# Seven block products for eight in a decoder's gate and up projections

## The edit

The first four pairs of a layer are computed as before. Of the others, each pair is a 2x2 block product: the weights' rows are gate and up, their columns the two halves of the 1,024 features, the activations' columns the two token halves. It is computed by the form of Strassen's method with seven products of 4 chunks each, in place of eight. The scale `rstd` is put into the activation blocks ahead. VectorE and GpSimd build four block sums of the weights (S1 to S4) for each pair; the four blocks and sums of activations (T1 to T4, and the scaled blocks) are built once a layer while pairs three and four run. The seven pieces are cast by ScalarE and their low parts subtracted by VectorE. A product's bank is copied out by ScalarE and then accumulated on by the next product. The hidden stays float32 until the stage's end, where it is split in groups of four chunks. In the mLSTM the weight sums of two successive blocks are issued one behind the other, to output partitions 0 to 3 and 32 to 35, which VectorE adds afterwards.

```diff
 # mLSTM
+                def weight_sums(j):
+                    hd, r, (b, t0, w) = ALL[j]
+                    e, n, c0 = j % 2, BLK[b][1], t0 - RANGES[r][0]
+                    opens = hd == 0 and (j % 8 in (0, 1, 2, 3))
+                    return nc.tensor.matmul(banks[6 + r][32 * e:32 * e + 4, c0:c0 + w], onecol[0:n, hd, :],
+                                            wbuf[j % 4][0:n, 0:w], start=opens, stop=False, skip_group_check=True)
...
-                    if mlstm:
-                        nc.tensor.matmul(banks[6 + r][0:4, c0:c0 + w], onecol[0:n, hd, :], wbuf[i % 4][0:n, 0:w],
-                                         start=(first and hd == 0), stop=(stop and hd == MH - 1), skip_group_check=True)
                     last = nc.tensor.matmul(banks[4 + r][:, c0:c0 + w], vt[0:n, b, hd * 128:(hd + 1) * 128],
                                             wbuf[i % 4][0:n, 0:w], start=first, stop=stop, skip_group_check=True)
+                    if mlstm and i % 2:
...
+                        for j in (i - 1, i):
+                            last = weight_sums(j)
 # feed-forward: places and the pieces
+        RIGHT = (B11, B21, T2, T3, T1, T4, B22)
+        pc_h = [at("piece_high", 6160 + 1024 * j, [128, 512], F32R) for j in range(7)]
+        pc_l = [at("piece_low", 6672 + 1024 * j, [128, 512], F32R) for j in range(7)]
+        GROUPS = [(0, 4), (4, 8), (8, 12), (12, 16), (16, 20), (20, 22)]
...
+        def piece_src(slot, j):
+            a11, a12, a21, a22 = raw_of(slot)
+            return (a11, a12, S2, S3[:, :], S1, a22, S4[:, :])[j]
 # TensorE
-                with pe.Fori(1, 11) as i:
-                    for q in range(4):
...
+                for q in range(4):
...
+                def product(i, slot, j):
+                    bank = banks[3 * slot + (0, 2, 0, 1, 0, 1, 0)[j]][:, 0:HF]
+                    wh, wl = chunks(pc_h[j][:, :], 4), chunks(pc_l[j][:, :], 4)
+                    _, xh, xl = RIGHT[j]
+                    pe.wait_ge(pc_low, upto(i, slot, 7, j + 1))
+                    for k in range(4):
+                        mm(bank, wh[:, k], xh[:, k, :], start=(j in (0, 1, 3) and k == 0), stop=False, skip_group_check=True)
+                        mm(bank, wh[:, k], xl[:, k, :], start=False, stop=False, skip_group_check=True)
+                        last = mm(bank, wl[:, k], xh[:, k, :], start=False, stop=(k == 3), skip_group_check=True)
+                    last.then_inc(pc_used, 1)
...
+                    product(i, slot, 1)
+                    pe.wait_ge(kept, upto(i, slot, 3, 1))
...
+                    product(i, slot, 2)
...
+                    product(i, slot, 3)
+                    pe.wait_ge(kept, upto(i, slot, 3, 2))
+                    product(i, slot, 4)
+                    pe.wait_ge(kept, upto(i, slot, 3, 3))
...
+                    product(i, slot, 5)
+                    pe.wait_ge(added, upto(i, slot, 3, 2))
...
+                    product(i, slot, 6)
...
+                def first_down_tile():
+                    pe.wait_ge(added, 3 * 18)
+                    pe.wait_ge(gated, 2 * 18)
+                    for kk in range(FC):
...
+                        for n, (c0, _) in enumerate(GROUPS):
+                            if c0 == kk:
+                                pe.wait_ge(hid_low_a[0], n + 1)
+                                pe.wait_ge(hid_low_b[n // 3], n % 3 + 1)
 # ScalarE, one pair (next_piece waits for the same piece's product, then casts the next pair's)
+                def unit_by_scalar(i, slot):
+                    product_1(i, slot)
+                    next_piece(i, slot, 0)
+                    next_piece(i, slot, 1)
+                    products_1_6(i, slot)
+                    next_piece(i, slot, 2)
+                    product_7_and_gate(i, slot)
+                    for j in (3, 4, 5):
+                        next_piece(i, slot, j)
+                    second_gate(i, slot)
+                    next_piece(i, slot, 6)
...
+                product_1(7, 1)
+                act.wait_ge(pc_used, 7 * 17 + 2)
+                hidden_high(0, 0)
+                hidden_high(1, 0)
+                products_1_6(7, 1)
+                hidden_high(2, 0)
+                hidden_high(0, 1)
+                product_7_and_gate(7, 1)
+                hidden_high(3, 0)
+                hidden_high(1, 1)
+                down_high(0)
+                hidden_high(4, 0)
+                hidden_high(2, 1)
+                down_high(1)
+                second_gate(7, 1)
+                hidden_high(3, 1)
+                hidden_high(4, 1)
+                hidden_high(5, 0)
+                hidden_high(5, 1)
 # VectorE: start of the stage, then one pair
+                up_evac(0, 0)
+                up_low(0, 1, 5)
+                scaled(B11[0], 0, 0)
+                up_evac(0, 1)
+                scaled(B12, 0, 1)
+                up_evac(0, 2)
+                up_evac(0, 3)
+                difference(T1[0], B12, B11[0], 2)
+                scaled(B21[0], 4, 0)
+                scaled(B22[0], 4, 1)
+                difference(T2[0], B22[0], T1[0], 5)
+                difference(T4[0], B21[0], T2[0], 6)
+                up_low(1, 0, 6)
...
+                def unit_by_vector(i, slot):
+                    after = (i, 1) if slot == 0 else (0 if i is None else i + 1, 0)
+                    w_sums(*after)
+                    piece_low(*after, 0)
+                    gate_sum(i, slot)
+                    for j in (1, 2, 3):
+                        piece_low(*after, j)
+                    second_up_sum(i, slot)
+                    piece_low(*after, 4)
+                    first_up_sum(i, slot)
+                    piece_low(*after, 5)
+                    piece_low(*after, 6)
 # GpSimd
-                        g.tensor_tensor(silu[:, slot, LIVE], silu[:, slot, LIVE], rstd[:, LIVE], ALU.mult)
...
+                with pool.Fori(0, 7) as i:
                     for slot in range(2):
...
+                        w_sum_3(i + 1, slot)
+                        gated_hidden(i, slot)
+                        w_sum_4(i + 1, slot)
```

More of the change, by code:

```diff
@@ L1125, in _ @@
                                                 start=False, stop=(bb == NB - 1), skip_group_check=True)
-                    last.then_inc(d_wu, 1)
+                    last.then_inc(d_wu, 2 if mlstm else 1)
             if beside is not None:
@@ L1921, in _ @@
                     send(sp, up[layer], u % 2, u)
-                with sp.Fori(0, 9) as i:
+                for u in (4, 5):
+                    when_split(u + 1)
+                    send(sp, up[layer], u % 2, u)
+                with sp.Fori(0, 8) as i:
                     for slot in range(2):
-                        when_split(i * 2 + (5 + slot))
-                        send(sp, up[layer], slot, i * 2 + (4 + slot))
-                with sp.Fori(0, 4) as i:
+                        sp.wait_ge(pc_low, i * 14 + (7 * slot + 7))
+                        send(sp, up[layer], slot, i * 2 + (6 + slot))
+                sp.wait_ge(pc_low, 7 * 18)
+                for slot in range(2):
+                    send(sp, down[layer], slot, slot)
+                with sp.Fori(0, 3) as i:
                     for slot in range(2):
-                        when_split(i * 2 + (23 + slot))
-                        send(sp, down[layer], slot, i * 2 + slot)
+                        when_split(i * 2 + (7 + slot))
+                        send(sp, down[layer], slot, i * 2 + (2 + slot))
                 if last_layer:
@@ L2061, in _ @@
                             (o_sq, 16), acc_h)
-                with pe.Fori(1, 11) as i:
-                    for q in range(4):
[L2065 to L2071, removed]
+                for q in range(4):
+                    p = q % 2
+                    pe.wait_ge(w_lo[p], 5 + q // 2)
+                    pe.wait_ge(tile_evac[q], 1)
+                    wh, wl = chunks(u_h[p][:, :]), chunks(u_l[p][:, :])
+                    for k in range(KC):
+                        last = both(q, wh[:, k], wl[:, k], x_of(x_h, k), x_of(x_l, k), k == 0, k == KC - 1)
+                    last.then_inc(used[p], 1)
@@ new lines, in seven_products @@
+                def seven_products(i, slot):
+                    first = i is None
+                    if first and slot == 0:
+                        pe.wait_ge(tile_evac[0], 2)
+                        pe.wait_ge(tile_evac[1], 2)
+                        pe.wait_ge(block_by_pool, 2)
+                    elif first:
+                        pe.wait_ge(tile_evac[2], 2)
+                    else:
+                        pe.wait_ge(gated, upto(i, slot, 2, 2, -2))
+                    product(i, slot, 0)
+                    if first and slot == 0:
+                        pe.wait_ge(block_by_pool, 3)
+                    product(i, slot, 1)
+                    pe.wait_ge(kept, upto(i, slot, 3, 1))
+                    if first and slot == 0:
+                        pe.wait_ge(block_low, 2)
```

(136 more changed lines are left out.)

284 lines of the change are left out of this document (220 added, 64 removed).

## The computation

```python
def swiglu(x, wg, wu, wd):                    # both layers; wg, wu 1024x2816, wd 2816x1024
    return (jax.nn.silu(x @ wg) * (x @ wu)) @ wd

# mlstm_chunk, layer 0 (4 heads)
w_intra = jnp.einsum('bhtd,bhsd->bhts', q, k) * jnp.exp(logD - m_t[..., None])
num = jnp.einsum('bhts,bhsv->bhtv', w_intra, v) + w_inter[..., None] * jnp.einsum('bhtd,bhdv->bhtv', q, C)
den = jnp.sum(w_intra, axis=-1) + w_inter * jnp.einsum('bhtd,bhd->bht', q, n)
```

## Baseline

| | before |
|---|---|
| median of 3 runs | 1742.39 us |
| the profiled execution: its own time / its span | 1739.33 / 1737.8 us |
| mean granted TensorE clock | 0.953 |
| TensorE matmuls busy | 1620.0 us (93%), 12261 instructions |
| TensorE weight loads busy | 1501.2 us (86%) |
| VectorE busy | 814.2 us (47%) |
| ScalarE busy | 482.6 us (28%) |
| GpSimd busy | 291.0 us (17%) |
| DMA | 160.91 MB, mean 93 GB/s |

### One profiled run, no edit

One profiled execution on the slowest core, in us unless ns is written; L12 is line 12 of the kernel. 1 busy time (PEld: TensorE's weight loads), 2 busy tenths in 40 slices (PEclk: granted clock), 3 DMA queues, 4 the chain that ended last, 5 costly groups with the idle time before them and its releaser, 6 DMA issues. The chain is left out here.

```text
span 1737.8 us, 30782 instructions
## 1 busy us (share of the span) xinstructions
PE 1620.0 (93%) x12261; PEld 1501.2 (86%) x12261; DVE 814.2 (47%) x1489; ACT 482.6 (28%) x747; POOL 291.0 (17%) x370
## 2 busy tenths in 40 slices
PE   8999989988989999999999899997498999999996
PEld 6999965766588999999999799974398999999996
DVE  5333544544557544444222867326658444443225
ACT  3111322335344222222112422125234222222111
POOL 2411001300000333334000100001301434332000
PEclk9999988989999999999999999988599999999998
DMA  4323051677350223233332132211220232334221
GB/s 138 92 82 85 25 176 33 213 225 244 112 155 26 73 72 97 73 96 92 99 85 76 51 115 76 86 49 55 68 80 25 73 97 75 94 98 108 71 62 52
DMA packets 225844, 160.91 MB, mean 93 GB/s; under 512 B 17949, under 2 KB 206089, under 8 KB 225760
## 3 DMA queue, kind: packets, MB, share of 16 engines
q1 hardware_dynamic: 222480, 157.94, 31.3%
q0 software_dynamic: 3280, 1.85, 0.5%
HBM read 150.13 MB, written 9.89 MB: 92 GB/s over the span
## 5 line engine op out<-in xcount | busy, mean ns | idle before, releaser
L2174 ACT CAST w_high<-ring 128x1024 fp32r<-128x1024 f32 (+1 forms) x148 | 165.4, 1118 | 729.2 <-PE psum L1975 705.3
L1975 PE MATMUL psum<-mixed_high,w_high 128*128 128x280 f32 (+1 forms) x1472 | 308.3, 291 | 14.9 <-DVE mixed_low L2371 13.0
L1975 PE MATMUL psum<-mixed_high,w_low 128*128 128x280 f32 (+1 forms) x1472 | 308.6, 291 | 0.0
L1975 PE MATMUL psum<-mixed_low,w_high 128*128 128x280 f32 (+1 forms) x1472 | 307.2, 290 | 0.0
L2363 DVE TENSOR_TENSOR w_low<-ring,w_high 128x1024 fp32r<-128x1024 f32 (+1 forms) x148 | 236.1, 1595 | 135.2 <-ACT w_high L2174 135.2
L1975 PEld LDWEIGHTS psum<-mixed_high,w_high 128*128 128x128 f32 x1472 | 234.0, 189 | 16.0 <-DVE w_low L2363 13.7
L1975 PEld LDWEIGHTS psum<-mixed_high,w_low 128*128 128x128 f32 x1472 | 234.4, 190 | 0.0
L1975 PEld LDWEIGHTS psum<-mixed_low,w_high 128*128 128x128 f32 x1472 | 233.0, 189 | 0.0
L2579 POOL TENSOR_TENSOR silu<-silu,rstd 128x560 f32<-128x560 f32 (+1 forms) x44 | 60.7, 1379 | 597.9 <-DVE silu L2443 597.9
L2443 DVE TENSOR_TENSOR silu<-silu,psum 128x280 f32<-128x280 f32 (+1 forms) x88 | 34.9, 438 | 153.0 <-PE psum L1975 151.4
L343 PE MATMUL psum<-normed_high,w_low 128*128 128x280 f32 x448 | 94.6, 292 | 0.0
(11 more groups left out here) (489 smaller groups left out, 3186.9 us busy)
## 6 DMA issues: line engine op xcount, KB each, us to landing
ring<-in_ffn_wd SPq DMA_DIRECT2D x16, 1408.0 KB, 7.0
ring<-in_ffn_wg SPq DMA_DIRECT2D x40, 512.0 KB, 4.1
ring<-in_ffn_wu SPq DMA_DIRECT2D x40, 512.0 KB, 5.2
ring<-in_w_in_even SPq DMA_DIRECT2D x14, 1024.0 KB, 5.5
ring<-in_w_in_odd SPq DMA_DIRECT2D x12, 1024.0 KB, 5.2
ring<-in_cache_fox_k SPq DMA_DIRECT2D x44, 256.0 KB, 4.2
projected<-in_cache_fox_v SPq DMA_DIRECT2D x28, 256.0 KB, 3.0
projected<-in_cache_fox_k SPq DMA_DIRECT2D x20, 256.0 KB, 4.0
```

The lines of the kernel that those rows point to most:

```text
L1975: done = mm(banks[2 * tl + a][:, 0:HF], w, m[a], start=first and s == 0, stop=last and s == 2)
L2174: nc.scalar.copy(dst, src).then_inc(w_hi[p], 1)
```

## Measured

The edit hardly moved the run time (-0.39%).

| | before | after |
|---|---|---|
| median | 1742.37 us (20 runs, 1736.25 to 1752.49) | 1736.18 us (20 runs, 1727.25 to 1745.32) |
| the profiled execution: its own time / its span | 1739.33 / 1737.8 us | 1745.32 / 1743.8 us |
| mean granted clock of that execution | 0.953 | 0.931 |
| TensorE matmuls busy | 1620.0 us, 12261 instructions | 1583.6 us, 11829 instructions |
| VectorE / ScalarE / GpSimd busy | 814.2 / 482.6 / 291.0 us | 1047.6 / 631.9 / 348.5 us |

The ratio of after to before is 0.9961, 95% interval 0.9943 to 0.9979: faster by 0.4%, 6 us, where 35 us were forecast.

A forecast was written before the change was run, and what follows sets the result against it. The prediction took TensorE to bound the kernel where the change acts, busy all 100 us of 100 in the gate and up loop. Its terms, 55 - 5 - 19 + 4 = 35 us saved, gave 1707 us, likely range 1686 to 1729 us.

The forecast's parts named there:

- Twelve matmuls less for each of 36 pairs: Gate and up loop: a pair costs 84 matmuls for 96, 1.54 us less; 55 us over two layers, all on the path.
- The tightest turn inside the loop: From the fourth product's end to the seventh's start: near 2.9 us against 3.1 us; 0.15 us a pair allowed, 5 us lost.
- TensorE waits about 4.5 us a layer: Start of gate and up stage: VectorE's slices and differences (12 us) precede the third pair's low part; TensorE waits 4.5 us.
- The end of the stage: ScalarE's casts precede the last gate, which the first down tile needs; it ends about 5 us after the last product.
- the way to the other side: GpSimd and VectorE slow each other, VectorE's 6.8 us a pair become 11.5; about 1775 us; slower by over 1%: chance 0.06.
- The mLSTM sums: mLSTM weight sums, 16 us on TensorE: overlapping pairs save up to 8 us; 5 counted, less 1 us of VectorE copies.

## Review

### Why the gain was forecast six times too large

- **The main cause of the outcome.** The loop gained what was forecast, and the two ends of the stage gave almost all of it back. A pair went from 12.35 to 10.84 us (54 us over 36 pairs), but TensorE waits 10.1, 4.4 and 4.4 us a layer at the ends where it waited for nothing before, and behind these waits it runs for some microseconds at half clock (27 matmuls in layer 0, 47 in layer 1, 7.6 us in all). Layer 0's whole gate and up stage shrank by 2.8 us, layer 1's by 2.2 us. The start of the stage waits for VectorE, which builds the activation blocks while GpSimd, subtracting at the same time, holds it up. With GpSimd's block work at the start replaced by zeros the two stages were 11.5 us shorter, and the kernel ran at 1723.5 us against 1736.2 us.
- **Twelve matmuls less for each of 36 pairs, 55 us, all on the path:** right in size, 54 us.
- **The tightest turn inside the loop, 0.15 us a pair lost:** the turn fitted; the pairs follow one another without a wait, and the 5 us were not lost.
- **The start of the stage, "TensorE waits about 4.5 us a layer": this is the step that failed.** It measured 14.5 us, 20 us more over both layers. Two things were wrong. The sum took each operation of VectorE at its length alone: the slices and differences, 12 us in the sum, took 15.4 us, and the low part behind them 3.56 us for 1.22, since GpSimd worked beside them. Those 5.6 us are the distance from 4.5 to the first wait of 10.1 us. And the sum stopped there: VectorE's backlog ran on to 619 us, to a weight sum that a cast, and behind it on ScalarE a copy, waited for, which is the second wait of 4.4 us. That it is not one badly placed operation was shown by putting the third pair's low parts first: the first wait went from 10.1 to 0.9 us, others came for it, and the kernel took 1740.1 us. With GpSimd's block work left out 8.1 us of the 14.5 stayed; that they are VectorE's own work fits both runs, but no run took that work away.
- **The end of the stage, 5 us a layer behind the last gate:** 4.4 us, the size right, the reason only half. With the gate moved ahead the wait stayed 4.4 us, for the low part of the down weights, 3.6 us long beside GpSimd, ended as late. With GpSimd's three operations there left out as well it was 2.0 us.
- **Contention of VectorE and GpSimd as the way to the other side:** the mechanism was named, but priced for the wrong place. It was put over every pair, at 11.5 us of VectorE for 6.8. VectorE was busy 43.4 of 50 us in the loop, so 9.4 us a pair, and TensorE still 50 of 50. The ends, where VectorE had no time to spare, were left out. The 1775 us put on it do not follow from its terms either: 11.5 us is less than the 12.35 us of a pair before, so 36 pairs would still gain some 31 us, and with 19 us for the ends and 4 us for the sums the time would be about 1726 us.
- **The clock was left out of the sum without a reason.** It fell to 0.50 to 0.66 behind each wait. In the gate and up and the down stages of both layers 142 matmuls ran at half clock after and some 15 before, at 0.1 us each about 13 us. Not all of it is on the path: with TensorE kept busy in the three waits by idle matmuls the clock stayed at 1.00 in layer 0's stage, yet that stage was as long (276.4 for 276.7 us), for VectorE set its start anyway. But these four stretches together were 6 us shorter, most of it in the down stages, and the median fell by 7 us, to 1729.0 us.
- **The mLSTM sums, 4 us less:** the size fits, as far as it can be told. A stretch of the sums went from 49.5 to 44.5 us, with the clock at 0.81 for 0.90. The sums alone gave a ratio of 0.9965 (0.9936 to 0.9994), with medians 2.4 us apart, and in their one profiled execution the stretch kept its full clock and took 36.4 us. "Up to 8 us" was right for full clock.
- Together, in the profiled executions: the stages gave 5 us, the sums 5 us, where the medians show 6 us. What is missing lies in stretches that the change left alone and that ran at a lower clock: the down stages took 6 us more, and the mean granted clock was 0.936 over the executions after (median of 20) against 0.951 before (median of 23). How much of this each execution pays was not resolved; executions of one kernel lie over 15 us apart, the longer ones with the lower clock.

### What to carry to other kernels

A loop whose fast engine is unburdened by loading the others must be costed at its two ends too: list there, for every engine, all that must be built before the loop can run, and look for the first point at which the engine has no slack. Where VectorE works on two tensors in SBUF and a GpSimd operation that reads SBUF is already running, count VectorE's operation as running after it, not beside it (3.56 us here for 1.22). And when a wait has two conditions that end within half a microsecond, the releaser in the profile is a guess; moving the one that it names is the test. A wait that is put into a kernel also costs clock behind it, and the stage that follows pays for it: here matmuls without use in the added waits took 2.8 and 1.7 us off the down stages, which the change did not touch.

### What the runs showed of the hardware

- VectorE's subtraction of two SBUF tensors, 1.22 us for 1,024 columns and 1.63 us for 1,408 alone, took 3.56 and 3.62 us beside a GpSimd subtraction. Beside GpSimd writes of zeros, 1.03 us each, two differences took 2.69 us together, as alone. A difference that had started 0.04 us ahead of GpSimd's subtraction took about 1.4 us.
- Two matmuls with four output partitions each, at partitions 0 and 32, of 272 columns and full float32, ran in the time of one: 0.63 us for both, 0.62 us for one before.
- TensorE stood for 10.1 us, and in the five microseconds in which it began again the granted clock was 0.50 (1.2 GHz); with matmuls whose results nobody reads in that wait it stayed at 1.00.
- Behind one and the same wait of 3.2 us, ahead of layer 0's last down tile, the granted clock was 1.00 before (940 to 950 us) and 0.53 after (940 to 945 us). It fell there in all six profiled executions with block products and in neither of the two without; why is not shown.
